# Last block: a norm pass moved to ScalarE and GpSimd, the last tile's columns in two halves of 256

**Profile.** The page is one execution under the profiler, slowest core; times in us unless marked ns, Lnnn a source line. Parts: engine busy times, 40 slices in busy tenths (PEclk is TensorE's granted clock), DMA queues, the critical chain, the costliest instruction groups (busy, mean ns, idle before and its releaser), DMA issues.

```text
span 1523.0 us, 26897 instructions; the slowest of 8 cores (1518.8 to 1523.0 us)
## 1 busy us (share of the span) xinstructions
PE 1459.8 (96%) x9002; PEld 760.9 (50%) x9002; DVE 993.7 (65%) x1799; ACT 559.3 (37%) x1050; POOL 233.3 (15%) x242
## 2 busy tenths in 40 slices
PE   4979999989999999999999999999999999999997
PEld 2545544436444554455544454544644445444443
DVE  6676667666676857667576776767667685762735
ACT  4386333342333433334433433334333343331110
POOL 4121112220011201111011211112001120110101
PEclk9999999999999999999999999999999999999999
DMA  9893999966333553345533454335633354334653
GB/s 181 233 221 90 191 216 205 213 219 211 111 111 124 191 187 109 99 137 194 180 112 111 158 184 158 98 125 171 216 111 111 124 185 135 110 99 152 196 163 112
DMA packets 65568, 238.14 MB, mean 156 GB/s; under 512 B 7550, under 2 KB 7806, under 8 KB 65304
## 3 DMA queue, kind: packets, MB, share of 16 engines
q1 hardware_dynamic: 55068, 198.65, 40.8%
q0 software_dynamic: 10368, 37.79, 12.4%
HBM read 220.71 MB, written 38.80 MB: 170 GB/s over the span
## 4 chain that ended last, share of the span: by engine, by line
PE 76%; DVE 10%; issue 5%; DMA 4%; POOL 2%; ACT 1%; DVEq 1%; SPq 0%; POOLq 0%; ACTq 0%
PE PB L612 52%; PE PB L851 16%; DMA wd_s<-WS 2%; POOL LNS L560 2%; DVE LNS L1046 1%; PE PB L642 1%; DVE LNS L1045 1%; DVE AT L1279 1%; DVE TOK L1063 1%; DVE SGF L1271 1%; PE PB L801 1%; DMA WS<-w_fd 1%; PE PB L803 1%; PE PB L807 1%; DVE OGB L1239 1%
## 5 line engine op out<-in xcount | busy, mean ns | idle before, releaser
L612 PE MATMUL PB<-HT,WS 128*128 128x512 bf16 x3216 | 732.1, 380 | 6.8 <-DMA WS<-gu_s 5.2
L612 PEld LDWEIGHTS PB<-HT,WS 128*128 128x128 bf16 x3216 | 305.8, 98 | 357.2 <-issue 23.4
L851 PE MATMUL PB<-WS,AT 128*128 128x512 bf16 x1328 | 298.1, 379 | 2.8 <-DVE AT L1279 2.5
L560 POOL TENSOR_TENSOR LNS<-LNS,C 128x1 f32<-128x1 f32 (+1 forms) x97 | 140.8, 1452 | 888.0 <-DVE LNS L1050 888.0
L1034 ACT ACTIVATE SGF<-PB 128x512 f32<-128x512 f32 x176 | 105.1, 597 | 333.7 <-PE PB L612 328.0
L1271 DVE SCALAR_TENSOR_TENSOR SGF<-SGF,PB 128x512 f32<-128x512 f32 x176 | 120.7, 686 | 162.1 <-ACT SGF L1034 161.1
L851 PEld LDWEIGHTS PB<-WS,AT 128*128 128x128 bf16 x1328 | 127.3, 98 | 150.5 <-issue 7.6
L1279 DVE SCALAR_TENSOR_TENSOR AT<-SGF,PB 128x512 bf16<-128x512 f32 x176 | 120.3, 683 | 44.5 <-PE PB L612 41.6
L1063 DVE SCALAR_TENSOR_TENSOR TOK<-TOK,LNS,LNC 128x1024 f32<-128x1024 f32 x95 | 121.7, 1282 | 33.5 <-POOL LNS L560 33.5
L910 ACT ACTIVATE HT<-PB 128x1024 bf16<-128x1024 bf16 x64 | 64.9, 1026 | 174.8 <-PE PB L642 174.6
L612 PE MATMUL PB<-WS,HT 128*128 128x256 bf16 (+1 forms) x1152 | 118.7, 263 | 7.2 <-DVE QTZ L1157 7.2
(11 more groups left out here) (151 smaller groups left out, 1371.5 us busy)
## 6 DMA issues: line engine op xcount, KB each, us to landing
WS<-gu_s SPq DMA_DIRECT2D x154, 512.0 KB, 3.7
WS<-wd_s SPq DMA_DIRECT2D x77, 512.0 KB, 3.4
WS<-wi_s SPq DMA_DIRECT2D x57, 512.0 KB, 4.5
TOK<-x SPq DMA_DIRECT2D x32, 512.0 KB, 8.7
out<-TOK POOLq DMA_DIRECT2D x28, 512.0 KB, 5.2
WS<-w_gu POOLq DMA_DIRECT2D x16, 512.0 KB, 10.7
gu_s<-WS SPq DMA_DIRECT2D x16, 512.0 KB, 10.5
WS<-w_fd POOLq DMA_DIRECT2D x11, 512.0 KB, 11.4
```

The source lines that it names most:

```text
L560: pool.tensor_tensor(out=L[:, 14:15], in0=L[:, 14:15], in1=C32[0:L.shape[0], C_NH:C_NH + 1], op=ALU.pow).then_inc(g_rs, 1)
L612: ins = pe.matmul(o, lhsT=l, rhs=r, start=(idx == 0), stop=(idx == n - 1))
L851: ins = pe.matmul(PB[own + j][:, :], lhsT=AT[:, fc, j * 128:(j + 1) * 128], rhs=W[:, w0:w0 + 512], start=(fc == 0), stop=(fc == NFC - 1))
```

**Timings so far.**

| what | value |
|---|---|
| PE busy over the span | 1459.8 us, 96% |
| VectorE busy | 993.7 us, 65% |
| ScalarE busy / GpSimd busy | 559.3 us, 37% / 233.3 us, 15% |
| granted TensorE clock, mean of core 6 | 0.995 |
| 96 to 104 us: PE busy, VectorE busy, of 8 us | 6.01, 7.37 |
| 104 to 112 us: PE busy, VectorE busy, of 8 us | 6.42, 6.74 |
| 120 to 130 us: PE busy, VectorE busy, of 10 us | 10.00, 8.55 |
| start of the first n1 (L1045), the eight cores | 103.5 to 104.4 us |
| issue of the loads of LNC rows 4 and 5 (L519), the eight cores | first 90.8 to 93.7 us, second 91.4 to 94.4 us |
| their time from issue to landing, the longer of the two on each core | 16.8 to 18.1 us |

**Task.**

```python
h = layer_norm(concat([meta, x]), ln_in_g, ln_in_b)
mix = hybrid_mixer(h, ...)        # w_out . [sliding-window attention || gated linear attention]
h = layer_norm(ALPHA * h + mix, ln1_g, ln1_b)
ffn = (silu(h @ w_gate) * (h @ w_up)) @ w_down
h = layer_norm(ALPHA * h + ffn, ln2_g, ln2_b)
# layer_norm: y = (x - mean) * rsqrt(var + eps) * g + b, over 1024 columns
```

**Modification.** In the last block, tiles 0 to 2: the second norm pass becomes a product on ScalarE (Identity with a scale) and a sum with LNC row 5 on GpSimd, and the sum of tile j-1 stands in the order after the norm of tile j. Their store waits for that sum. The last tile's second half of columns is accumulated in two halves of 256, in banks 3 and 4, each with its own eviction and statistics. The semaphores m_ln2 and m_btok are gone: rows 4 and 5 now count on m_lnc, and every norm after the input norm waits for m_lnc to be 64; BTOK and WG2 share m_tab. NT, the width of the meta-key table, goes from 36 to 33, and the statistics tile from 16 to 24 columns.

```diff
             for j in range(4):
-                order += [("dt", b, j)] + [(kind, b, j) for kind in ("n2", "m2")]
+                order += [("dt", b, j), ("n2", b, j)] + ([("m2", b, j - 1)] if j > 0 else [])
+            order.append(("m2", b, 3))
...
                     if i < 3:
-                        on.wait_ge(d_lo, lnn[("n2", b, i)] + 1)
+                        on.wait_ge(g_fin, i + 1)
                         sp.dma_start(out=dst, in_=TOK[s][:]).then_inc(m_end, 16)
...
                         for k in range(4, 6):
-                            sp.dma_start(out=LNC[:, k, :], in_=lnv[k].partition_broadcast(128)).then_inc(m_ln2, 16)
+                            sp.dma_start(out=LNC[:, k, :], in_=lnv[k].partition_broadcast(128)).then_inc(m_lnc, 16)
...
+                elif kind == "m2" and i < 3:                      # GpSimd
+                    t = TOK[tok(b, i)]
+                    on.wait_ge(a_fin, i + 1)
+                    pool.tensor_tensor(out=t[:], in0=t[:], in1=LNC[:, 5, :], op=ALU.add).then_inc(g_fin, 1)
...
-                    for m in range(12, 22):                       # dt on TensorE
-                        ...
-                            ins = pe.matmul(PB[i][:, :], lhsT=AT[:, fc, tc], rhs=W[:, w0:w0 + 512], start=False, stop=(fc == NFC - 1))
-                    ins.then_inc(p_dt, 1)
+                    for k, c0, n in ((i, 0, 512),) if i < 3 else ((3, 0, 256), (4, 256, 256)):
+                        for m in range(12, 22):
+                            ...
+                                ins = pe.matmul(PB[k][:, 0:n], lhsT=AT[:, fc, tc], rhs=W[:, w0:w0 + n], start=False,
+                                                stop=(fc == NFC - 1))
+                        ins.then_inc(p_dt, 1)
...
+                elif kind == "m2" and b + 1 == nblk and i < 3:    # ScalarE
+                    n = lnn[("n2", b, i)]
+                    t, L = TOK[tok(b, i)], LNS[n % 4]
+                    on.wait_ge(g_rs, n + 1)
+                    on.wait_ge(d_lt, n + 1)
+                    act.activation(out=t[:], in_=t[:], func=AF.Identity, scale=L[:, 20:21]).then_inc(a_fin, 1)
...
                     else:                                         # n1 and n2 on VectorE
-                        on.wait_ge(m_lnc, 32)
+                        on.wait_ge(m_lnc, 64)
                         on.wait_ge(d_h1, 2 * T + 2)
                         if kind == "n2":
-                            on.wait_ge(m_ln2, 32)
-                            on.wait_ge(d_hr, 8 * b + 5 + i)
+                            on.wait_ge(d_hr, 8 * b + 5 + i + (step == ("n2", nblk - 1, 3)))
...
-                elif kind in ("m0", "m1", "m2"):
+                elif kind in ("m0", "m1", "m2") and not (kind == "m2" and b + 1 == nblk):
...
                 elif kind == "dt":                                # VectorE
-                    on.wait_ge(p_dt, i + 1)
-                    t = TOK[tok(b, i)]
-                    dve.scalar_tensor_tensor(out=t[:, 512:1024], in0=t[:, 512:1024], scalar=ALPHA, in1=PB[i][:, :],
-                                             op0=ALU.mult, op1=ALU.add).then_inc(d_hr, 1)
+                    n = lnn[("n2", b, i)]
+                    t, cols = TOK[tok(b, i)], (512,) if i < 3 else (256, 256)
+                    for m, c in enumerate(cols):
+                        on.wait_ge(p_dt, i + m + 1)
+                        cs = slice(512 + m * c, 512 + m * c + c)
+                        dve.scalar_tensor_tensor(out=t[:, cs], in0=t[:, cs], scalar=ALPHA, in1=PB[i + m][:, 0:c],
+                                                 op0=ALU.mult, op1=ALU.add).then_inc(d_hr, 1)
+                        if i == 3 and m == 0:
+                            on.wait_ge(d_hr, 8 * b + 5 + i)
+                            dve.bn_stats(out=LNS[n % 4][:, 6:12], in_=t[:, cs])
```

More of the change, by code:

```diff
@@ L24 @@
 NX = 4
-NT = 36
+NT = 33
 NWI, NWD = 9, 11
@@ L335, in build @@
         SS = sb("SS", [128, 2, 4], F32)
-        LNS = [sb(f"LNS{i}", [128, 16], F32) for i in range(4)]
+        LNS = [sb(f"LNS{i}", [128, 24], F32) for i in range(4)]
         PB = [es.enter_context(nc.psum_tensor(f"PB{i}", [128, 512], F32)) for i in range(8)]
@@ L365, in build @@
         sem = lambda n: es.enter_context(nc.semaphore(n))
-        m_ln0, m_lnc, m_c16, m_c32, m_wg2, m_aug, m_btok, m_wgl, m_wout, m_wof, m_ln2 = (
-            sem(n) for n in ("m_ln0", "m_lnc", "m_c16", "m_c32", "m_wg2", "m_aug", "m_btok", "m_wgl", "m_wout", "m_wof", "m_ln2"))
+        m_ln0, m_lnc, m_c16, m_c32, m_tab, m_aug, m_wgl, m_wout, m_wof = (
+            sem(n) for n in ("m_ln0", "m_lnc", "m_c16", "m_c32", "m_tab", "m_aug", "m_wgl", "m_wout", "m_wof"))
         m_x = [sem(f"m_x{i}") for i in range(12)]
@@ L383, in build @@
             "p_o", "p_u", "p_ot", "p_op", "p_sc", "p_pv", "p_gu", "p_dn", "p_dj", "p_dt"))
-        (a_set, a_meta, a_hb, a_ht, a_kp, a_k, a_glr, a_ge, a_sp, a_cu, a_q, a_tg, a_kh, a_sq, a_ot, a_pt, a_ptm, a_sg) = (
+        (a_set, a_meta, a_hb, a_ht, a_kp, a_k, a_glr, a_ge, a_sp, a_cu, a_q, a_tg, a_kh, a_sq, a_ot, a_pt, a_ptm, a_sg, a_fin) = (
             sem(n) for n in ("a_set", "a_meta", "a_hb", "a_ht", "a_kp", "a_k", "a_glr", "a_ge", "a_sp", "a_cu", "a_q", "a_tg", "a_kh",
-                             "a_sq", "a_ot", "a_pt", "a_ptm", "a_sg"))
+                             "a_sq", "a_ot", "a_pt", "a_ptm", "a_sg", "a_fin"))
         (d_cs, d_le, d_set, d_meta, d_ls, d_lv, d_lt, d_lo, d_vp, d_vs, d_qg, d_kg, d_vg, d_r, d_rg, d_am, d_u, d_sbf, d_og, d_rd, d_ost,
@@ L392, in build @@
             "d_sbf", "d_og", "d_rd", "d_ost", "d_h1", "d_sg", "d_at", "d_hr", "d_pt"))
-        g_set, g_rs, g_se, g_ss = (sem(n) for n in ("g_set", "g_rs", "g_se", "g_ss"))
+        g_set, g_rs, g_se, g_ss, g_fin = (sem(n) for n in ("g_set", "g_rs", "g_se", "g_ss", "g_fin"))
         NDSET = 8
@@ L478, in _ @@
                             sp.dma_start(out=XM, in_=meta).then_inc(m_meta, 16)
-                    sp.dma_start(out=WG2[:], in_=wg2).then_inc(m_wg2, 16)
-                    sp.dma_start(out=BTOK[:], in_=btok.partition_broadcast(128)).then_inc(m_btok, 16)
+                    sp.dma_start(out=WG2[:], in_=wg2).then_inc(m_tab, 16)
+                    sp.dma_start(out=BTOK[:], in_=btok.partition_broadcast(128)).then_inc(m_tab, 16)
                     on.wait_ge(g_set, 3)
@@ L559, in _ @@
                     on.wait_ge(d_lv, n + 1)
-                    pool.tensor_tensor(out=L[:, 14:15], in0=L[:, 14:15], in1=C32[0:L.shape[0], C_NH:C_NH + 1],
+                    pool.tensor_tensor(out=L[:, 20:21], in0=L[:, 20:21], in1=C32[0:L.shape[0], C_NH:C_NH + 1],
                                        op=ALU.pow).then_inc(g_rs, 1)
@@ L678, in _ @@
                 elif kind == "lg":
-                    on.wait_ge(m_wg2, 16)
+                    on.wait_ge(m_tab, 32)
                     on.wait_ge(a_glr, b + 1)
@@ L850, in _ @@
                                 bank(own + j, d_hr, 8 * b + 4 * hf + j + 1)
-                            ins = pe.matmul(PB[own + j][:, :], lhsT=AT[:, fc, j * 128:(j + 1) * 128], rhs=W[:, w0:w0 + 512],
+                            n = 256 if own == 0 and j == 3 else 512
+                            ins = pe.matmul(PB[own + j][:, 0:n], lhsT=AT[:, fc, j * 128:(j + 1) * 128], rhs=W[:, w0:w0 + n],
                                             start=(fc == 0), stop=(fc == NFC - 1))
+                            if n == 256:
+                                if fc == 0:
+                                    bank(4, d_hr, 8 * b + 9)
+                                ins = pe.matmul(PB[4][:, 0:n], lhsT=AT[:, fc, j * 128:(j + 1) * 128], rhs=W[:, w0 + n:w0 + 2 * n],
+                                                start=(fc == 0), stop=False)
                         if s == 10 and j < 3:
@@ L856, in _ @@
                 elif kind == "dt":
-                    for m in range(12, 22):
[L858 to L861, removed]
-                            ins = pe.matmul(PB[i][:, :], lhsT=AT[:, fc, tc], rhs=W[:, w0:w0 + 512], start=False, stop=(fc == NFC - 1))
-                    ins.then_inc(p_dt, 1)
+                    for k, c0, n in ((i, 0, 512),) if i < 3 else ((3, 0, 256), (4, 256, 256)):
+                        for m in range(12, 22):
+                            W = weights(("dn", b, m))
+                            for sub in range(2):
+                                fc = 2 * (m - 11) + sub
+                                w0 = (m % 2) * 1024 + sub * 512 + c0
+                                ins = pe.matmul(PB[k][:, 0:n], lhsT=AT[:, fc, tc], rhs=W[:, w0:w0 + n], start=False,
+                                                stop=(fc == NFC - 1))
+                        ins.then_inc(p_dt, 1)
         @block.scalar
@@ L1038, in _, with norm_first @@
             on = Waits(dve)
-            def norm_first(n, t, L, gain, begun=False):
+            def norm_first(n, t, L, gain, begun=False, thirds=False):
                 P = t.shape[0]
@@ L1045, in norm_first @@
```

(27 more changed lines are left out.)

**Outcome.** New time over old: 1.0049, so close to no change.

The changed kernel took 1531.12 us, the median of three executions (1530.08, 1531.12 and 1531.82), against a median of 1523.34 us for four of the kernel before. The ratio is 1.0049, with a 95% interval of 1.0036 to 1.0063. The profiled one took 1530.08 us; the spans of its cores lay between 1524.9 and 1528.3 us, on average 1526.7, where they had been 1520.4 on average.

What follows compares the result with a forecast made beforehand. VectorE was taken to set the pace at the end, with TensorE 100% busy from 120 us on. The sum was 1523.6 + 7 (block 0 wait) - 0.5 (tail) = 1530.1 us, with 1526.0 to 1533.0 to hold it 8 times in 10.

Steps and rivals of the forecast that it cites:

- The mechanism: Block 0: the first n1 waits for all four LNC loads, the later of rows 4 and 5 landing at about 112.4 us.
- the wait on the slowest core: Block 0: the slowest core also has the longest wait; charged 7 us, less than the 8.4 us worked out for core 6.
- the delays of the cores: Block 0, before the first n1: VectorE would stand 8.4 us on core 6 and some 5 to 8 us over the cores.
- work behind the wait could run ahead: Block 0: some work behind the wait can run ahead, so 7 us is charged, less than 8.4.
- The gain at the end: Last block: about 2.3 us from dropped second passes, some 0.7 us from halves of 256; after the late store, 0.5 us net.
- three stores would then end together: End of the last block: tile 2's store starts about 1519 us and three stores end together near 1523.
- The sum on GpSimd: Last block, tile 2: the 128x1024 sum comes after the last power, supposed to take twice VectorE's 1.28 us.
- the strongest other side: Block 0 and tail: under 3 us of wait remains, the tail gives 2 back, about 1524.5 us; no chance of its own.

**Why the prediction was right, and where it was off.**

**The main cause.** The change made the first norm of block 0 wait for two loads that it does not use. With that wait alone added to the old kernel the time was 1530.0 us, against 1523.5 us beside it; with that wait alone taken out of the changed kernel the time was 1522.8 us, against 1531.1. Everything in the last block, the other merged semaphore and the smaller tables came to nothing that could be measured.

**The mechanism was forecast and held.** The prediction said that bias and gain rows 4 and 5, issued at 91 to 94 us and landing 17 to 18 us later, would now hold up a norm that had begun at about 104 us. They did: on the slowest core VectorE stood still for 9.12 us and the norm began at 111.07 us in place of 103.45. The Trainium skill's DMA: Bandwidth & Descriptors, in the section on why a DMA increments its semaphore by 16, says that with two transfers in flight on one semaphore a count below the full one can pass before the earlier has landed; by that rule the merged semaphore leaves no smaller count to wait for safely, and the wait has to cover all four loads. No run here tried the smaller count.

**Its size was about right, part of the reasoning wasn't.** The forecast charged 7 us to the wait on the slowest core; the wait alone cost 1530.0 - 1523.5 = 6.5 us in the old kernel, and taking it out of the changed one gave 1531.1 - 1522.8 = 8.3 us, two values that the scatter of the executions doesn't separate. It took the delays of the cores as some 5 to 8 us; measured against the kernel before they were 3.8 to 7.6 us, on average 5.4, since on some cores the loads had been issued up to 3.7 us earlier. Core 6, for which it had worked out 8.4 us, stood for 4.1. That the slowest core is the one that waits longest held in both profiled kernels with the wait (9.1 and 9.0 us). The forecast argued that less than the whole delay would pass, because work behind the wait could run ahead. That step failed: on core 1 TensorE found 0.45 us of work in 8 us of the wait, and the delay grew, from 5.4 us at the first norm of the block to 7.2 us at the fourth, with 6.1 us at the start of the last stretch. The clock was not in the sum at all. TensorE had idled for the wait, and in the next 8 us its granted clock on core 1 was 0.64 where it had been 1.00. The same 36 matmuls took 5.76 us there in place of 4.57, and on every core their stretch grew by as much as the delay did, on average 1.8 us. Both errors made the forecast cost too low for its delay; against them, the delays themselves were shorter than worked out. So the errors offset each other, and it is partly luck that 7 us lies between the two measured costs.

**The gain at the end was mis-sized.** The forecast saw that VectorE, freed from the second passes, would meet TensorE at the last tile, and that three stores would then end together; it took 0.5 us as the net gain. It was 0: the end of the span lay 22.8 to 23.1 us behind the first eviction of the last down projection, and 22.7 to 22.9 before. The sum on GpSimd was sized well, at twice VectorE's 1.28 us: it took 2.35 us. The Trainium skill's GPSIMD Engine Reference, section 3.1, gives 1.96 times VectorE's time for an add of 2048 columns; here the ratio to VectorE's fused pass is 2.35 / 1.28 = 1.8. What was missed is that this sum also holds VectorE: the first half of the last tile's second norm pass took 2.67 us in place of 0.75. With tile 2's sum left out the stretch was 2.5 us shorter; with the second input of that pass taken from PSUM, VectorE was 1.9 us earlier and the end the same, as the stores still stood behind the sum. The forecast's idea that the late store and those behind it set the end was thus enough for the result, though not for VectorE's time.

**The total.** 1530.1 us was forecast and 1531.1 measured; the strongest other side, in which the wait is mostly hidden, did not come about. Only on one core of one execution, with the wait alone in the old kernel, did the loads come in time, and that core then took 1519.0 us.

**What to carry to other kernels.**

Before semaphores are merged, list for each waiter which transfers the new count covers and when they land; a wait grows to the latest of them, and an engine that works in order passes it to all the work behind. Look at the landing times in the trace even where a diff speaks of another end of the kernel. And when work is moved to an idle engine in a closing stretch, follow what comes behind it in every queue: here the moved sum held both VectorE's last pass and, by the order of the store queue, the last tile's stores, and speeding up VectorE alone gave nothing.

**What the runs showed of the hardware.**

- A VectorE operation with two inputs in SBUF stood still beside a GpSimd sum of 128x1024 float32. It began 0.21 us behind the sum's start and ended 0.55 us behind the sum's end (1521.83 + 2.67 against 1521.62 + 2.33), 2.67 us in place of 0.75. With one input in PSUM it took 0.74 us beside the same sum; nor were the second 256-column eviction (0.42 us) and statistics (0.43 us), which have one SBUF input, held up while tile 1's sum ran. The Trainium skill's SBUF — State Buffer, section "Who interferes with whom", says so: a VectorE instruction with two SBUF inputs contends with a GpSimd instruction that reads SBUF, one with at most one does not (outside VectorE's 2-port modes), and whichever issues later is blocked. The traces agree.
- After an idle stretch of TensorE on core 1 (0.45 us busy in 8) the mean granted clock over the next 8 us was 0.64, a mix of 1.2 and 2.4 GHz; with the wait alone in the old kernel it was 0.50 on core 1 and 0.52 on core 4, and 1.00 on core 6, which had not waited. The first 36 matmuls behind the wait took 5.76 us on core 1 of the changed kernel in place of 4.57, and on average over the cores a delay of 5.4 us had so become 7.2 us some 30 us later.
- Splitting the last tile's 512 columns into two groups of 256 cost TensorE nothing that shows: on core 1 its last stretch took 17.56 us with 100 matmuls, and 17.57 us with 80 before.
